# A hybrid decoder layer on one core: the ring slots of the keys, the place of the state decode, the norm of the heads, and extra products on TensorE

## What was changed

Cut to what acts on order and work; the renumbering of semaphores is left out.

1. The page ring uses slots 10 and 11 in place of 2 and 3; the block that stood in slot 10 now goes to slot 2, loaded by ScalarE's queue after block 1. The first four key groups are issued without a wait for a projection block.
2. The state decode stands among the halves of the last projection block, ahead of the softmax's later steps, with the states in slots 2 and 3. ScalarE multiplies the states by the forget values; VectorE does one fused step for each head in place of three steps for each state.
3. Each head of the recurrence has its own sum of squares, root, reciprocal and scaling.
4. The split of the expert biases goes from GpSimd (after the values) to ScalarE and VectorE (among the values).
5. Behind each group of value products TensorE does three products of constants, 128x128 by 128x256 in bf16, whose result is not read.

```diff
-    BLOCK_SLOT = [0, 2, 4, 8, 10, 4, 8]
+    BLOCK_SLOT = [0, 2, 4, 8, 2, 4, 8]
-    PAGE_SLOTS = (6, 7, 0, 1, 2, 3)
+    PAGE_SLOTS = (6, 7, 10, 11, 0, 1)
+        ones_16 = ones[:, :].bitcast(BF16)
...
-        for m in range(4):
-            work(QUARTER, "block", 6, m)
+        HALVES = [(QUARTER / 2, "block", 6, m, k) for m in range(4) for k in range(2)]
+        for p, b in zip("aabababb", (0, 2, 0, 4, 2, 6, 4, 6)):
+            if p == "a":
+                work(0.0, "states", b)
+                work(0.0, "states", b + 1)
+            work(2.0 if p == "a" else 2.6, f"hgd_{p}", b)
+            work(*HALVES.pop(0))
...
+                if p == "e" and h == HH - 1:
+                    for c in range(HH - 2):
+                        work(0.5, "head_norm", c)
...
-        for p, b in zip("aabababb", (0, 2, 0, 4, 2, 6, 4, 6)):
-            work(2.0 if p == "a" else 3.0, f"hgd_{p}", b)
-            if (p, b) == ("a", 2):
-                work(0.0, "hg_sq", HH - 1)
+        work(0.5, "head_norm", HH - 2)
...
             load_w_in(2)
+            pages(cache_k, 0, 2, CPG * 2)
+            pages(cache_k, 0, 3, CPG * 3)
             load_w_in(3)
-            load_w_in(4)
-            for c in range(2, NS):
-                pages(cache_k, 0, c, CPG * c, (S("pt_mm"), 4 * (PAGE_SLOTS[c] // 2) + 4))
+            for c in range(4, NS):
+                pages(cache_k, 0, c, CPG * c, (S("pt_mm"), 4))
...
                 m.then_inc(S("v_used"), 1)
+                if j == 0:
+                    pe.wait_ge(S("mx_ok"), 2)
+                for k in range(3):
+                    mm(bank[3][:, 0:2 * P], ones_16[:, 0:P], ones_16, start=True, stop=True)
...
+            def head_norm(h):
+                pe.wait_ge(S("hg_sq"), h + 1)
+                pe.wait_ge(S("hs_ev"), 4 + h)
+                mm(bank[3][:, 0:NT], ones[:, :], sq4[1][:, h, :], start=True, stop=True).then_inc(S("hs_mm"), 1)
...
+            def states_f(b):
+                if b == 0:
+                    act.wait_ge(S("st_in"), 16)
+                for h in range(HH):
+                    f = A(states[:, b, h, :], states[:, b, h, :], ACT.Copy, scale=proj[:, HF + h, T + b:T + b + 1])
+                f.then_inc(S("st_f"), 1)
...
-                    TT(t, bank[6 + b % 2][:, :].rearrange("p (h v) -> p h v", h=HH), kb, M).then_inc(S("vb_used"), 1)
-                    d(TT(states[:, b, :, :], states[:, b, :, :], fb, M))
-                    dve.wait_ge(S("vb_used"), b + 1)
-                    TT(states[:, b, :, :], states[:, b, :, :], t, SU).then_inc(S("st_new"), 1)
+                    for h in range(HH):
+                        last = STT(states[:, b, h, :], bank[6 + b % 2][:, h * P:(h + 1) * P], k_new_T[:, h, b:b + 1],
+                                   states[:, b, h, :], M, AD)
```

More of the change, by code:

```diff
@@ L167, in hybrid_layer_kernel @@
         STAGES = {
[L168 removed]
+            "pool_stage": ["const_a", "const_b", "const_c", "const_d", "new_rows", "silu_s", "codes_ok"],
             "pe_stage": ["g_ready", "ff_mm", "qnat_mm", "lfn_mm", "snew_mm", "st_o", "lgT_mm", "lg_mm", "rk_mm", "tot_mm"],
             "act_stage": ["lb_exp", "ff_exp", "ff_ln", "c8_ok", "snew_ok", "hf_sig", "f_ok", "knew_ok", "st_o_ev", "lgT_ok", "gT_ok"],
[L171 removed]
+            "dve_stage": ["lb_in", "ff_na", "ff_w", "lf_one", "lfT_ok", "q_nat", "lf_nat", "bias_0", "bias_1",
                           "stz_zero", "tot_ok", "list_ok", "moe_done"],
@@ L209, in hybrid_layer_kernel @@
         rep_rows = rstd[:, 0:256]
-        states = ring[:, 10:12, :].rearrange("p a (b h v) -> p (a b) h v", h=HH, v=P)
+        states = ring[:, 2:4, :].rearrange("p a (b h v) -> p (a b) h v", h=HH, v=P)
         k_rows, v_rows = rows[:, :, 0:512], rows[:, :, 512:1024]
@@ L229, in hybrid_layer_kernel @@
         rs4 = (arena_at(3712 + 4 * NT, 4 * NT).rearrange("p (c t) -> p c t", c=4), proj[:, HQ:HQ + 4, :])
-        NORM_BANKS = ((3, 2, 4, 3), (0, 1, 5, 6))
+        NORM_BANKS = ((3, 2, 4, 3), (3, 3, 3, 3))
         OUT_BANKS = ((2, 4), (0, 1))
@@ L273, in hybrid_layer_kernel @@
         order_no = small[:, 112:113]
+        minus_one = small[:, 113:114]
         rest = tuple(arena_at(512 * i, 512) for i in range(5))
@@ L282, in hybrid_layer_kernel @@
         b_down_sb = arena_at(6016, D)[0:E, :]
-        w_ple_sb = ring[:, 3, :].rearrange("p (c n) -> p c n", n=D)
-        p_rows = ring[:, 2, 0:3 * PLE].rearrange("p (i d) -> p i d", i=3)
+        w_ple_sb = ring[:, 11, :].rearrange("p (c n) -> p c n", n=D)
+        p_rows = ring[:, 10, 0:3 * PLE].rearrange("p (i d) -> p i d", i=3)
         p_T = hi_rows[:, :, :].rearrange("p a b -> p (a b)")[:, 0:2 * NT].rearrange("p (c t) -> p c t", c=2)
@@ L391, in hybrid_layer_kernel @@
                     work(0.0, "hg_sq", h - 1)
-        for p, b in zip("aabababb", (0, 2, 0, 4, 2, 6, 4, 6)):
-            work(2.0 if p == "a" else 3.0, f"hgd_{p}", b)
-            if (p, b) == ("a", 2):
-                work(0.0, "hg_sq", HH - 1)
+        work(0.5, "head_norm", HH - 2)
         for j in range(NCHUNK):
             PAGES.append((T_V + 2.6 * j, 1.2, "seq_v", j))
+            if j in (2, 4, 7):
+                PAGES.append((T_V + 2.6 * j + 1.0, 0.0, "bias", j // 3 if j != 4 else 1))
             if j == NCHUNK // 2 - 1:
@@ L504, in _ @@
                 pages(cache_v, 32, (NCHUNK + j) % NS, CPG * j, (S("k_used"), NCHUNK - NS + j + 1))
+            sp.wait_ge(S("z_ok"), 1)
+            for j in range(3):
+                load(b_up_rows[E * (j + 1):E * (j + 2), :], b_up[0], "bup_in")
             with sp.Fori(1, NCHUNK // NS) as t:
@@ L531, in _ @@
                 expert(0, 0, True, s)
-            v_free(2)
-            v_free(3)
+            v_free(10)
+            v_free(11)
             load(p_rows[:, 0:2, :], p_prompt[0, 0].rearrange("(i p) d -> p i d", p=P), "wple_in")
@@ L536, in _ @@
             load(w_ple_sb, w_ple[0].rearrange("(c p) n -> p c n", p=P), "wple_in")
+            sp.wait_ge(S("st_out"), 16)
+            for s in (2, 3):
+                expert(0, 0, True, s)
             sp.wait_ge(S("fo_ev"), 1)
@@ L540, in _ @@
             load(b_down_sb, b_down[0], "wr_in")
-            sp.wait_ge(S("mix_ok"), 4)
-            for j in range(3):
-                load(b_up_rows[E * (j + 1):E * (j + 2), :], b_up[0], "bup_in")
             sp.wait_ge(S("h_mm"), KC)
@@ L547, in _ @@
                 expert(0, 0, True, s)
-            sp.wait_ge(S("st_out"), 16)
+            sp.wait_ge(S("pw_mm"), KC)
             for s in (10, 11):
-                expert(0, 0, True, s)
-            sp.wait_ge(S("pw_mm"), KC)
-            for s in (2, 3):
                 expert(0, 0, True, s)
@@ L593, in _ @@
             fill(eps, EPS)
+            fill(minus_one, -1.0)
             fill(ident[:, :], 0.0)
@@ L665, in _ @@
                 last.then_inc(S("k_mul"), 1)
[L667 to L679, removed]
+            gp.wait_ge(S("silu_sig"), 1)
+            gp.tensor_tensor(proj[:, HQ:HQ + 4, T:NT], proj[:, HQ:HQ + 4, T:NT], tmp4[:, :, T:NT], ALU.mult)\
+              .then_inc(S("pool_stage"), once("pool_stage", "silu_s"))
             gp.wait_ge(S("u_ready"), 2 * KC)
@@ L912, in hgd_a @@
                 if b0 == 0:
-                    pe.wait_ge(S("hg_ats"), HH)
-                    pe.wait_ge(S("hg_o_ev"), HH)
+                    pe.wait_ge(S("nat_ev"), 9)
+                    pe.wait_ge(S("fx_z"), FH)
+                    pe.wait_ge(S("fx_pt"), FH)
                 for b in (b0, b0 + 1):
                     if b >= 2:
-                        pe.wait_ge(S("vb_used"), b - 1)
+                        pe.wait_ge(S("st_new"), b - 1)
                     mm(bank[6 + b % 2][:, :], negsel[:, b, :], hi_rows[0:B, 2, :], start=True, stop=True)\
@@ L922, in hgd_b @@
                 if b0 == 0:
-                    pe.wait_ge(S("hg_S"), HH)
+                    pe.wait_ge(S("fx_o_ev"), FC)
+                    pe.wait_ge(S("pool_stage"), AT["silu_s"])
                 for b in (b0, b0 + 1):
@@ L936, in hg_b @@
                 if h == 0:
-                    pe.wait_ge(S("nat_ev"), 9)
-                    pe.wait_ge(S("fx_z"), FH)
-                    pe.wait_ge(S("fx_pt"), FH)
+                    pe.wait_ge(S("st_new"), B)
                 pe.wait_ge(S("hg_qk"), h + 1)
@@ L953, in hg_c @@
                 if h == 0:
-                    pe.wait_ge(S("fx_o_ev"), FC)
+                    pe.wait_ge(S("act_stage"), AT["st_o_ev"])
                     pe.wait_ge(S("pt_ev"), 28)
@@ L979, in norm_a @@
             def norm_a(k):
+                pe.wait_ge(S("hs_ready"), 1)
                 for c in range(4):
[L981 to L985, removed]
+                    if c == 3:
                         pe.wait_ge(S("hs_ev"), 1)
-                    mm(bank[NORM_BANKS[k][c]][:, 0:NT], ones[:, :] if k else pair_ones[:, :], sq4[k][:, c, :],
+                    mm(bank[NORM_BANKS[0][c]][:, 0:NT], pair_ones[:, :], sq4[0][:, c, :],
                        start=True, stop=True).then_inc(S("hs_mm"), 1)
```

(79 more changed lines are left out.)

8 lines of the change are left out of this document (2 added, 6 removed).

## The program it belongs to

```python
def hybrid_layer(h, p_emb, s0, fox_past, lw):
    u = rmsnorm(h, lw['g_mix'])
    proj = u @ lw['w_in']
    hq, hf, hi, hg, fq, fk, fv, ff = split(proj)
    q_h = silu(hq); f_h = lb + (1.0 - lb) * sigmoid(hf); k_h = 1.0 - f_h; v_h = hi
    o_h, s_new = hgrn2_chunked(q_h, k_h, v_h, log(f_h), s0)   # S_t = diag(f_t) S_{t-1} + k_t v_t^T, o_t = S_t^T q_t
    o_h = head_rmsnorm(o_h, lw['g_hg_out']) * silu(hg)        # 4 heads, state 128 x 128 per head
    o_f = fox_prompt_attn(...) if fox_past is None else fox_decode_attn(...)   # 8 heads of 64, over keys and values of the cache
    o_f = head_rmsnorm(o_f, lw['g_fox_out'])
    h = h + concatenate([o_h, o_f], -1) @ lw['w_out']
    h = h + moe_ffn(rmsnorm(h, lw['g_mlp']), ...)             # 32 experts, top 4, 1024 -> 2048 -> 1024, blocks of 128 rows
    return h + sigmoid(h @ lw['w_ple_gate']) * (p_emb @ lw['w_ple']), s_new, k_f, v_f, logf
```

## The kernel as it stood

| | before |
|---|---|
| device time, median of 3 | 1517.61 us |
| profiled execution, its time and span | 1518.69 us, span 1516.9 us |
| PE, weight load, DVE, ACT, POOL busy | 1293.9, 611.6, 416.0, 227.6, 178.7 us |
| mean granted TensorE clock | 0.931 |
| DMA | 516.62 MB, mean 341 GB/s |
| first expert product starts | 469.80 us |

### Its profile

One profiled execution on the slowest core, in us unless ns is written; L12 is line 12 of the kernel. 1 busy time (PEld: TensorE's weight loads), 2 busy tenths in 40 slices (PEclk: granted clock), 3 DMA queues, 4 the chain that ended last, 5 costly groups with the idle time before them and its releaser, 6 DMA issues.

```text
span 1516.9 us, 17993 instructions
## 1 busy us (share of the span) xinstructions
PE 1293.9 (85%) x6461; PEld 611.6 (40%) x6461; DVE 416.0 (27%) x786; ACT 227.6 (15%) x448; POOL 178.7 (12%) x172
## 2 busy tenths in 40 slices
PE   6996877767987999988988888889889888898787
PEld 3674554125663334333333333233333333333346
DVE  3365546226644112011110210121102101201223
ACT  2221423111121101101101101011011010110111
POOL 4389960004000000000000000000000000000000
PEclk9997887767697999999999999999999999999898
DMA  9397667992435899999999999999999999999940
GB/s 322 110 355 269 218 212 270 372 396 57 148 130 206 347 416 418 418 418 416 419 418 418 416 419 419 416 417 419 419 416 417 419 419 416 418 418 418 415 161 29
DMA packets 130777, 516.62 MB, mean 341 GB/s; under 512 B 13666, under 2 KB 18579, under 8 KB 96851
## 3 DMA queue, kind: packets, MB, share of 16 engines
q1 hardware_dynamic: 120914, 501.65, 83.2%
q10 hardware_dynamic: 9680, 13.94, 2.7%
q0 software_dynamic: 144, 0.52, 0.1%
HBM read 511.54 MB, written 4.53 MB: 340 GB/s over the span
## 4 chain that ended last, share of the span: by engine, by line
PE 34%; DMA 25%; SPq 23%; DVE 7%; issue 4%; ACT 3%; POOL 3%; ACTq 0%; DVEq 0%; POOLq 0%
DMA ring<-in_w_up_dram 23%; SPq L516 11%; SPq L520 9%; PE bank L1125 6%; PE bank L1156 6%; PE bank L731 4%; PE bank L1100 3%; POOL ring L664 3%; SPq L484 2%; PE bank L1228 2%; PE bank L999 2%; DVE arena L1636 1%; PE bank L927 1%; DMA ring<-in_cache_v_dram 1%; PE bank L698 1%
## 5 line engine op out<-in xcount | busy, mean ns | idle before, releaser
L1125 PE MATMUL bank<-ring,proj 128*64 128x512 f32 x2112 | 491.7, 599 | 78.4 <-DMA ring<-in_w_up_dram 76.8
L1125 PEld LDWEIGHTS bank<-ring,proj 128*64 128x64 f32 x2112 | 138.1, 136 | 425.4 <-DMA ring<-in_w_up_dram 221.2
L1156 PE MATMUL bank<-ring,arena 128*64 128x512 f32 x1056 | 237.1, 602 | 6.7 <-ACT arena L1484 6.7
L1966 DVE TENSOR_SCALAR arena<-bank 128x512 f32<-128x512 f32 x33 | 22.8, 692 | 777.8 <-PE bank L1134 777.8
L1156 PEld LDWEIGHTS bank<-ring,arena 128*64 128x64 f32 x1056 | 73.7, 138 | 148.2 <-issue 139.6
L731 PE MATMUL bank<-uT,ring 128*128 128x264 f32 x448 | 119.0, 418 | 0.8 <-issue 0.8
L664 POOL TENSOR_TENSOR ring<-ring,rows 128x512 f32<-128x512 f32 x84 | 103.1, 1266 | 44.9 <-ACT rows L1316 27.1
L1480 ACT ACTIVATE arena<-arena 128x512 f32<-128x512 f32 x33 | 20.8, 630 | 563.2 <-DVE arena L1966 563.2
L731 PEld LDWEIGHTS bank<-uT,ring 128*128 128x128 f32 x448 | 88.0, 204 | 26.3 <-issue 9.5
L1636 DVE TENSOR_REDUCE arena<-ring 128x32 f32<-128x2048 f32 x32 | 72.6, 2280 | 23.1 <-POOL ring L664 23.1
L1100 PE MATMUL bank<-arena,proj 128*128 128x128 bf16 x816 | 60.5, 228 | 11.3 <-DVE arena L1945 11.3
(11 more groups left out here) (349 smaller groups left out, 977.6 us busy)
## 6 DMA issues: line engine op xcount, KB each, us to landing
ring<-in_w_up_dram SPq DMA_DIRECT2D x264, 1024.0 KB, 20.8
ring<-in_w_down_dram SPq DMA_DIRECT2D x132, 1024.0 KB, 23.7
ring<-in_cache_k_dram SPq DMA_DIRECT2D x128, 256.0 KB, 4.5
ring<-in_cache_v_dram SPq DMA_DIRECT2D x128, 256.0 KB, 4.6
ring<-in_w_in_dram SPq DMA_DIRECT2D x5, 2048.0 KB, 16.1
ring<-in_w_in_dram ACTq DMA_DIRECT2D x2, 2048.0 KB, 14.1
ring<-in_w_out_dram ACTq DMA_DIRECT2D x2, 2048.0 KB, 10.6
ring<-in_w_ple_gate_dram SPq DMA_DIRECT2D x2, 2048.0 KB, 10.4
```

The source lines that it names most:

```text
L1125: last = mm(bank[q][64 * hf:64 * hf + 64, :], x_slots[:, k, 64 * u:64 * u + 64], ring[:, k, q * 1024 + hf * 512:q * 1024 + hf * 512 + 512] ...
L1156: last = mm(bank[4][at:at + 64, :], hidden_T[:, (kk % 4) * P + (kk // 4) * 64:(kk % 4) * P + (kk // 4) * 64 + 64], ring[:, 8 + kk // 2, (k ...
```

## Expected

It took the expert weights' transfers at 418 GB/s as the bound after the first expert product. About 30 us less behind the values, 4 us given back and 3 us gained ahead made about 29 us less: 1489 us, 1473 to 1506 us.

## Measured

Slower: a run takes 1.1% more time than it did.

The changed kernel takes 1534.93 us (median of 4 runs, 1532.85 to 1535.82), the kernel before 1516.48 us in the runs beside it: ratio 1.0114, 95% interval 1.0093 to 1.0134. It is slower.

A forecast was written before the change was run, and what follows sets the result against it.

The forecast's parts named there:

- 26 us gained behind: Behind the values: about 30 us less from decode, VectorE product and norms, with 4 us given back for the heads.
- the expert stream sets the pace: From the first expert on: transfers at 418 GB/s without a gap; the gain is how far the first expert product comes forward.
- decode and earlier keys nearly cancel: Ahead of the values: most of GpSimd's 17.63 us idle time goes, 23 us of decode come in; 3 us gained.
- the 17 us that GpSimd's wait had promised: Ahead of the values: GpSimd idles 17.63 us for a key group; with four groups loaded at once most goes.
- 23 us of decode leave the stretch behind the values: Chain from 325 to 472 us: the decode's 8.4% and 7.4%, 23 us, leave when moved ahead of the values.
- the heads' shift gives back 4 us: Recurrence heads start after the decode and so end later among the values: 4 us given back, an estimate.
- the norms one by one, counted as a gain of 3 us: Behind the values: norms head by head shorten the end by about 3 us of 5 us.
- VectorE is freed from a product slowed by GpSimd, 4 us: Behind the values: a VectorE product took 4.20 us while GpSimd split biases; without that split 4 us come off.
- the constants cost nothing: Among the values: three constant products, 0.64 or 0.34 us a group, mostly fit into the page wait; no cost.
- The way to the other side: Low clock exceeds transfers by some 20 us, decode delays softmax 23 us; near 1531 us; slower by over 0.5%: 0.06.

The follow-up runs named there:

- three other kernels with the decode in the same place: The changed kernel without the constant products (1527.81 us), with the heads' estimated costs cut to 0.65 (1519.95 us), or with less traffic among the values (1528.46 us).

## Review

### Why the prediction was wrong

The prediction had 1489 us; the changed kernel takes 1534.93 us against 1516.48 us before. The main cause is the state decode's new place ahead of the value products. With the decode put back behind the heads, and the head norms back at the end with it, all other parts kept, the kernel took 1497.18 us: that place costs 38 us, more than the 20 us that the earlier keys bring.

Of the 38 us, 27.4 us stand ahead of the first value product and 14.5 us among the values; behind them that kernel is 3.5 us longer. Some 4 to 5 us of the 27.4 us are a lag that the changed kernel's profile has ahead of the decode and that three other kernels with the decode in the same place lack; its cause stays open, and without it the place costs about 33 us.

Against the kernel before, the changed kernel lost 9.1 us ahead of the values and 13.3 us among them, and gained 5.6 us behind them; the forecast had 3 us gained ahead, nothing among and 26 us gained behind. Point by point:

- **That the expert stream sets the pace and the gain is what the first expert product comes forward.** Held, with the other sign: the stream moved 417 GB/s as before (418), the first expert product came 17.2 us later, and the time rose by 18 us.
- **That decode and earlier keys nearly cancel ahead of the values, 3 us gained.** This failed. The earlier keys were worth the 17 us that GpSimd's wait had promised, and a little more: with the decode behind the heads, making the fifth and sixth key groups wait for the second projection block again moved the first value product from 234.96 to 256.31 us and the time from 1497.18 to 1517.61 us. The reason given, that four groups are loaded at once, was not the one: with the four still loaded at once GpSimd waited 20.49 us for the fifth. And the gain was outweighed, as the decode there cost 27.4 us at the first value product (262.40 against 234.96 us; 22 to 23 us in the three other kernels with the decode ahead of the values, which start them at 257.16 to 258.05 us). It came ahead of the softmax's first step, which began at 231.06 and not 216.48 us, and among its steps, which took 31.3 and not 18.5 us. Each engine carries out its part of one list in its order, so the softmax's steps on TensorE, VectorE and ScalarE came behind whatever decode step was put ahead of them there.
- **What the sum left out: the transfers among the values.** The store of the states and the output weights follow the decode in ScalarE's list, so they moved into the stretch that waits for value pages. 6.29 MB of ScalarE's queue ran there, before 1.68 MB. The stretch grew from 81.8 to 95.1 us; with 4 MB of them moved out, it fell by 10.3 us to 84.8 us. The rest of its growth fits the first 12 us of the stretch, where the pages came at 7 to 349 GB/s while the first groups of values alternated with the rest of the decode; that part was only read from the trace. The Trainium skill, in "DMA: Bandwidth & Descriptors", section "Issuing engines are not separate DMA queues", says that transfers started by different engines run on the same 16 DMA engines and interleave. The trace agrees: with both queues at work, from 278 to 320 us, the total was 377 to 412 GB/s in stretches of 10 to 12 us, and with the value pages' queue alone, from 320 to 345 us, 387 GB/s.
- **That 23 us of decode leave the stretch behind the values, 30 us with the rest, and that the heads' shift gives back 4 us.** The decode did leave, but the stretch shrank only by 5.6 us, from 83.8 to 78.2 us. The give-back was sized far too small. The estimated costs of the decode ahead of the heads pushed the heads down the list, so that four more of their steps, most of one head, stood behind the values; with the heads' costs cut in the list, and no work changed, that stretch fell by 9.7 us to 68.5 us. And the norms one by one, counted as a gain of 3 us, stand on the chain: 6.5 us from 402.83 to 409.35 us in which head 3 waits until the norms of heads 0 and 1 are done. The same 6.5 us are on the chain of the kernel with the heads' costs cut, so they are not part of the 9.7 us; what the norms are worth was read from the chains and not run by itself. Together the two are some 16 of the 20 us that are missing, if the whole 6.5 us is a loss.
- **That VectorE is freed from a product slowed by GpSimd, 4 us.** The product that took 4.20 us on the chain (4.28 us in the timeline, beside a subtraction of 4.12 us in GpSimd's bias split) takes 0.43 us in the changed kernel at 387.42 us, with GpSimd idle there. That held for the product; what it brings the whole kernel was not run by itself. The Trainium skill, in "SBUF — State Buffer", section "Who interferes with whom", says that a VectorE instruction with two inputs in the on-chip memory contends with a GpSimd instruction that reads it; with 4.28 us beside that subtraction and 0.43 us without it, the traces agree.
- **That the constants cost nothing.** Held in substance: without them the value stretch was 1.8 us shorter in the changed kernel, and 1.9 us longer in the kernel with the decode behind the heads, whose total went from 1497.18 to 1501.23 us without them, with overlapping intervals.

The way to the other side that the forecast named gave 1531 us, by two reasons: a low clock among the values that makes TensorE's work there exceed the transfers, and a softmax delayed by the decode's full 23 us with nothing gained from the keys. Half of the second held: the decode did delay the values by about its full 23 us. But the keys' gain was real. The clock among the values was higher with the constants (0.78 against 0.50 without them, from 280 to 300 us), and the transfers, at 385 to 404 GB/s from 280 to 360 us, still set the pace there. That 1531 us came close to the result is luck.

### What to carry to other kernels

Work moved off a tail into an earlier stretch is free only where the engines of that stretch wait at that point of their own order. Here it was put ahead of a softmax on which the next stream of pages hangs, and 23 us of work came back as 22 to 27 us of delay; the transfers and the heads that followed it in the list moved too. When one step of a generated order is moved, print the order and see what else changed places, above all loads and stores that now fall into a stretch that waits for transfers. A long wait of an otherwise busy engine for its data, as GpSimd's 17.63 us here, was worth its full length (20 us of the total) once nothing else was put into the space. Look for which load the engine waits: here it was the fifth, not the first four.

### What the runs showed of the hardware

With the decode behind the heads, the constants raised the granted clock of TensorE among the values from 0.68 to 0.91, from 260 to 280 us (1.00 is the upper level of 2.4 GHz, 0.50 the lower of 1.2 GHz). Of the groups of value products in that window one then took 1.90 us and most of the others 1.04 us; without the constants three took 1.90 us. No gain from it is shown: the groups waited for pages either way, for example 1.24 us ahead of a group of 1.04 us and 0.81 us ahead of one of 1.90 us, and the transfers moved 387 GB/s in both. It did not carry over either. Behind the last value product TensorE stood idle for 2.99 us with the constants and 3.13 us without, waiting for VectorE, and from 320 to 340 us the granted clock was 0.50, the lower level, with the constants and 0.66 without.

An issue of a transfer can hold the engine that issues it. Behind the store of the sample states on ScalarE's queue, the two loads of output weights took ScalarE 16.14 us to issue in the changed kernel, 18.48 us without the constants and 12.51 us with the heads earlier in the list. With no such store ahead of them they took 0.39 and 0.53 us, as in the kernel before.
